# One hybrid transformer step on 8 cores: modulation products interleaved one by one with the position DFT, a one-column silu, and square sums folded on VectorE

### What does this kernel compute?

```python
ctx_mod = silu(c_ctx) @ w_ada + b_ada          # 6 x 1024 values; latent tokens use silu(c)
def _rmsnorm(x, g): return x * rsqrt(mean(x * x, axis=-1) + EPS) * g
def _layer(x, mod, ...):                       # D_MODEL = 1024, D_FF = 4096
    sh_m, sc_m, gt_m, sh_f, sc_f, gt_f = split(mod, 6)
    h = _rmsnorm(x, g_pre_mix) * (1 + sc_m) + sh_m
    q, k, v, g, lr_f, lr_b, u = split(h @ w_in, SPLITS)
    o = ...                                    # two gated linear attention scans, per-head norm, gate silu(g)
    y_fno = _fourier_mix(u)                    # real 2-D DFT over positions and channels
    y = concat(o, y_fno) @ w_out
    x = x + gt_m * _rmsnorm(y, g_post_mix)
    h = _rmsnorm(x, g_pre_mlp) * (1 + sc_f) + sh_f
    f = square(relu(h @ w_fc1)) @ w_fc2
    return x + gt_f * _rmsnorm(f, g_post_mlp), s_f, s_b
```

### What does the change do?

The silu tile is zeroed and written in one of its 32 columns. The 8 modulation products go behind the DFT blocks 0, 0, 1, 2, 3, 4, 5, 5 (before: 0, 0, 0, 1, 1, 2, 2, 3). The copy and the transposes of the row move from blocks 3 and 4 to blocks 5 and 6, and the sum of the token bound from block 5 to 7. ScalarE's scale of the own tokens moves from block 5 to 6. The product of the condition with its sigmoid goes ahead of VectorE's modulation operations. In the first norm, 1/D and EPS move from GpSimd to ScalarE. In the post norms VectorE adds the squares of three tiles of each of the first two banks, and TensorE sums 4 tiles, not 8. Two of the maxima of w1's second group move from ahead of the norm to behind the split of the MLP's input, and their sum on TensorE moves behind the second tile's last product.

```diff
--- before.py
+++ after.py
@@ -242,6 +242,7 @@
     s_xsum, s_wvsum, s_hsum, s_wsum = (sem(n) for n in ("s_xsum", "s_wvsum", "s_hsum", "s_wsum"))
     s_up, s_relu, s_f, s_dn, s_dl = (sem(n) for n in ("s_up", "s_relu", "s_f", "s_dn", "s_dl"))
     s_fin2 = sem("s_fin2")
+    s_ypre = sem("s_ypre")
 
     V, S, G = nc.vector, nc.scalar, nc.gpsimd
     one = cst[:, C_ONE:C_ONE + P]
@@ -365,8 +366,6 @@
 
         @block.gpsimd
         def _(pool):
-            own = Steps(pool, own_pool)
-
             def rstd(out, mean, exponent):
 
                 return G.tensor_tensor(out, mean, exponent, ALU.pow)
@@ -377,9 +376,7 @@
 
             for n in range(9):
                 if n >= 1:
-                    pool.wait_ge(s_tsq, n)
-                    own.did(G.tensor_scalar(ssq[:, n - 1:n], ssq[:, n - 1:n], 1.0 / D, EPS, ALU.mult, ALU.add))
-                    own.settle()
+                    pool.wait_ge(s_tsq, 2 * n)
                     rstd(rst[:, n - 1:n], ssq[:, n - 1:n], neg).then_inc(s_trs, 1)
 
             pool.wait_ge(s_own_in, 32)
@@ -408,8 +405,12 @@
 
             for n in range(8):
                 act.wait_ge(s_trow, 2 * n + 2)
-                S.activation(junk, x_all[:, ORDER[n], :], ACT.Square, accum_out=ssq[:, n:n + 1]).then_inc(s_tsq, 1)
-                act.wait_ge(s_tsq, n + 1)
+                S.activation(junk, x_all[:, ORDER[n], :], ACT.Square, scale=D ** -0.5,
+                             accum_out=ssq[:, n:n + 1]).then_inc(s_tsq, 1)
+                if n == 0:
+                    act.wait_ge(s_neg, 2)
+                act.wait_ge(s_tsq, 2 * n + 1)
+                S.activation(ssq[:, n:n + 1], ssq[:, n:n + 1], ACT.Identity, bias=eps).then_inc(s_tsq, 1)
                 if n == 1:
                     for dst, src in ((gn[:, :], a["gains"]), (bada[:, :], a["b_ada"]), (cst[:, 0:C_ID], a["consts"][:, 0:C_ID])):
                         S.dma_start(dst, src).then_inc(s_gb, 16)
@@ -429,11 +430,12 @@
             for k in range(KT):
                 act.wait_ge(s_dftp, k + 1)
                 S.activation(xcv[:, k], b[4 + k % 4][:, 0:2 * T], ACT.Copy).then_inc(s_xc, 1)
-                if k == 3:
-                    modulation_row()
+                if k == 1:
                     act.wait_ge(s_cond, 16)
                     S.activation(sig_row, cbc[:, :], ACT.Sigmoid).then_inc(s_sigr, 1)
                 elif k == 5:
+                    modulation_row()
+                elif k == 6:
                     act.wait_ge(s_am, 1)
                     act.wait_ge(s_hcp, 1)
                     for n in range(KT):
@@ -521,7 +523,6 @@
                 S.activation(w1_hi[g % 2][:, m], w1_view(g)[:, m], ACT.Copy, scale=w_scl[:, g:g + 1]).then_inc(s_whi, 1)
 
 
-            act.wait_ge(s_neg, 2)
             values(0)
             values(1)
             for n, x in enumerate((decf_, decb)):
@@ -639,6 +640,8 @@
                                        op1=ALU.mult, accum_out=mod[:, j:j + 1]).then_inc(s_ada, 1)
 
             V.memset(lr_own[2 * RANK:2 * RANK + 1, :], 1.0).then_inc(s_lr, 1)
+            own.did(V.memset(silu, 0.0))
+            own.settle()
 
 
 
@@ -680,17 +683,18 @@
                         fold_even(n // 2 - 2)
                 else:
                     dve.wait_ge(s_sig, 1)
-                    V.tensor_tensor(silu, cst[:, C_COND:C_COND + KT].unsqueeze(2).to_broadcast([P, KT, 32]),
-                                    sig_c.unsqueeze(2).to_broadcast([P, KT, 32]), ALU.mult).then_inc(s_silc, 1)
+                    V.tensor_tensor(silu[:, :, 0], cst[:, C_COND:C_COND + KT], sig_c, ALU.mult).then_inc(s_silc, 1)
             fold_even(2)
             normed(3)
             fold_odd(3)
             fold_even(3)
 
             dve.wait_ge(s_tev, 16)
-            dve.wait_ge(s_tsq, 8)
+            dve.wait_ge(s_tsq, 16)
             V.tensor_copy(ho[:, :, 0:T - P], x_oth[:, :, OWN0:OTH]).then_inc(s_hcp, 1)
 
+            dve.wait_ge(s_sigr, 1)
+            V.tensor_tensor(cbc[:, :], cbc[:, :], sig_row, ALU.mult).then_inc(s_silu, 1)
             dve.wait_ge(s_gb, 48)
             dve.wait_ge(s_adt, 1)
             own.did(V.tensor_tensor(mod[:, 0:ADA1].rearrange("p (j c) -> p j c", j=4),
@@ -717,8 +721,6 @@
                 if k == 2:
                     dve.wait_ge(s_xsum, 1)
                     scales_of(x_inv, x_scl, b[0][:, 0:1]).then_inc(s_xscl, 1)
-            dve.wait_ge(s_sigr, 1)
-            V.tensor_tensor(cbc[:, :], cbc[:, :], sig_row, ALU.mult).then_inc(s_silu, 1)
             dve.wait_ge(s_wk, 16)
             V.tensor_reduce(wk_max, C[:, 0:2304], AX_X, ALU.max, apply_absolute_value=True).then_inc(s_wkmx, 1)
             later = iter(range(ADA1, ADA))
@@ -988,6 +990,15 @@
             for p in range(GM):
                 split_lo(p)
 
+            def add_squares(first):
+
+                for i in range(2):
+                    dve.wait_ge(s_ysq, first + i)
+                    q = ysq[:, 3 * i:3 * i + 3]
+                    own.did(V.tensor_tensor(q[:, 0], q[:, 0], q[:, 1], ALU.add))
+                    own.settle()
+                    V.tensor_tensor(q[:, 0], q[:, 0], q[:, 2], ALU.add).then_inc(s_ypre, 1)
+
             def inverse_rms(n):
                 dve.wait_ge(s_yrs, n)
                 own.did(V.reciprocal(rs_own[:, :], rs_own[:, :]))
@@ -1006,12 +1017,12 @@
                         own.settle(but=int(i < parts))
                         V.tensor_tensor(xw[:, part], xw[:, part], y[:, part], ALU.add).then_inc(done, 1)
 
-            for p in range(3):
-                weights_max(1, p)
+            add_squares(1)
+            weights_max(1, 0)
             dve.wait_ge(s_wadd, 1)
             inverse_rms(1)
             add_normed(1, s_x1, KT // 2)
-            weights_max(1, 3)
+            weights_max(1, 1)
             inverse_rms(2)
 
             for k in range(KT):
@@ -1021,6 +1032,8 @@
                 dve.wait_ge(s_hhi, k + 1)
                 V.scalar_tensor_tensor(out=h_lo[:, k], in0=ho[:, k], scalar=h_sh[:, k:k + 1], in1=h_hi[:, k],
                                        op0=ALU.add, op1=ALU.subtract).then_inc(s_hlo, 1)
+            for p in range(2, GM):
+                weights_max(1, p)
             weights_scale(1)
             for m in range(MT):
                 dve.wait_ge(s_relu, m + 1)
@@ -1033,6 +1046,7 @@
                         weights_max(*divmod(p, GM))
                 if m % GM == GM - 1 and m // GM + 2 < NG:
                     weights_scale(m // GM + 2)
+            add_squares(8)
             inverse_rms(3)
             add_normed(2, s_fin2, 2)
 
@@ -1083,14 +1097,14 @@
                         i = mm(b[4 + k % 4][:, T * odd:T * odd + T], src[:, t, P * k:P * k + P], dftv[:, t, T * odd:T * odd + T],
                                t == 0, t == TT - 1)
                 i.then_inc(s_dftp, 1)
-                for n in ((0, 1, 2), (3, 4), (5, 6), (7,), (), (), (), ())[k]:
+                for n in ((0, 1), (2,), (3,), (4,), (5,), (6, 7), (), ())[k]:
                     modulation(n)
-                if k == 4:
+                if k == 6:
                     pe.wait_ge(s_ade, 1)
                     for c in range(4):
                         i = pe.transpose(b[3][:, P * c:P * c + P], ada_row[:, P * c:P * c + P], cst[:, C_ID:C_ID + P])
                     i.then_inc(s_adt, 1)
-                elif k == 5:
+                elif k == 7:
                     pe.wait_ge(s_xb, 1)
                     pe.wait_ge(s_gb, 48)
                     summed(b[0][:, 0:1], x_bound, s_xsum)
@@ -1300,6 +1314,16 @@
             weight_sums(0)
             pe.wait_ge(s_wog, 32)
 
+            def sums_of_banks(n, n_sq):
+
+                for i in range(2):
+                    pe.wait_ge(s_ypre, 2 * (n - 1) + i + 1)
+                    mm(b[3][:, 0:T], one, ysq[:, 3 * i], i == 0, False)
+                pe.wait_ge(s_ysq, n_sq)
+                for k in (6, 7):
+                    i = mm(b[3][:, 0:T], one, ysq[:, k], False, k == KT - 1)
+                i.then_inc(s_yss, 1)
+
             def square_sums(n, ks):
 
                 pe.wait_ge(s_ysq, n)
@@ -1315,8 +1339,7 @@
             pe.wait_ge(s_mix, 2)
             for n in range(KT):
                 mix_out(n, range(1, HEADS, 2)).then_inc(s_wop, 1)
-            for i in range(3):
-                square_sums(1 + i, range(3 * i, min(3 * i + 3, KT)))
+            sums_of_banks(1, 3)
 
             def keep_busy(n):
 
@@ -1364,10 +1387,11 @@
                     i = down_tile(m, n)
                 i.then_inc(s_dn, 1)
 
-            weight_sums(1)
             for m in range(3):
                 up_hi(m)
             for m in range(3):
+                if m == 2:
+                    weight_sums(1)
                 up_lo(m)
             for m in range(MT - 3):
                 if 1 <= m:
@@ -1386,9 +1410,7 @@
                         pe.wait_ge(s_f, m + 1)
                     i = down_tile(m, n)
                 i.then_inc(s_dl, 1)
-            square_sums(8, range(0, 3))
```

(3 more changed lines are left out.)

### What did one profiled run look like?

The page is one execution under the profiler, slowest core; times in us unless marked ns, Lnnn a source line. Parts: engine busy times, 40 slices in busy tenths (PEclk is TensorE's granted clock), DMA queues, the critical chain, the costliest instruction groups (busy, mean ns, idle before and its releaser), DMA issues.

```text
span 350.5 us, 6353 instructions; the slowest of 8 cores (346.9 to 350.5 us)
## 1 busy us (share of the span) xinstructions
PE 325.7 (93%) x2686; PEld 270.0 (77%) x2686; DVE 245.0 (70%) x414; ACT 143.7 (41%) x247; POOL 20.6 (6%) x25
## 2 busy tenths in 40 slices
PE   2797969999999999999999998899999999999991
PEld 0587548999887555455569995699999999999991
DVE  1798002999996579998849989688785957746104
ACT  1676003964750293440013674364252442524141
POOL 0333000000400008000000000000000000000000
PEclk9999998999999999999999999899999999999997
DMA  7999999699452678099987999404999875326101
GB/s 187 321 323 340 272 336 347 220 325 311 160 180 108 238 198 281 2 273 307 328 291 286 305 338 343 171 2 155 354 299 340 295 256 226 130 113 220 52 2 69
DMA packets 17024, 81.53 MB, mean 233 GB/s; under 512 B 1615, under 2 KB 2801, under 8 KB 14308
## 3 DMA queue, kind: packets, MB, share of 16 engines
q1 hardware_dynamic: 15728, 78.47, 66.4%
q10 hardware_dynamic: 1268, 2.66, 2.7%
HBM read 80.25 MB, written 0.87 MB: 231 GB/s over the span
## 4 chain that ended last, share of the span: by engine, by line
PE 75%; DMA 11%; DVE 8%; SPq 3%; ACT 1%; issue 1%; DVEq 0%
PE bank L1042 73%; DMA sb_R<-w_ada 11%; SPq L297 2%; DVE sb_E L930 1%; DVE sb_R L638 1%; DVE sb_B L976 1%; DVE sb_rs_own L993 1%; DVE sb_scales L913 1%; DVE sb_B L1003 1%; PE bank L1190 1%; ACT sb_dft L617 1%; SPq L292 0%; PE bank L1192 0%; ACT sb_E L521 0%; DVE sb_s L948 0%
## 5 line engine op out<-in xcount | busy, mean ns | idle before, releaser
L1042 PE MATMUL bank<-sb_dft,sb_E 128*128 128x148 f16 x768 | 57.5, 230 | 1.3 <-ACT sb_dft L617 0.9
L1042 PEld LDWEIGHTS bank<-sb_dft,sb_E 128*128 128x128 f16 x768 | 53.5, 99 | 3.2 <-ACT sb_dft L617 1.4
L638 DVE SCALAR_TENSOR_TENSOR sb_R<-sb_R,sb_cbc 128x1024 f32<-128x1024 f32 x32 | 40.1, 1296 | 3.3 <-DMA sb_R<-w_ada_t 3.3
L1042 PE MATMUL bank<-sb_qkg,sb_A 128*128 128x148 f32 x256 | 35.7, 293 | 0.0
L930 DVE SCALAR_TENSOR_TENSOR sb_E<-sb_A,sb_scales,sb_E 128x1024 f16<-128x1024 f32 x24 | 30.5, 1280 | 6.9 <-ACT sb_E L521 6.9
L1042 PE MATMUL bank<-sb_qkg,sb_B 128*128 128x148 f32 x256 | 35.0, 292 | 0.0
L1042 PE MATMUL bank<-sb_C,sb_A 128*128 128x128 f32 (+2 forms) x176 | 31.6, 328 | 3.4 <-DVE sb_C L658 2.9
L521 ACT ACTIVATE sb_E<-sb_A,sb_scales 128x1024 f16<-128x1024 f32 x24 | 27.1, 1140 | 18.2 <-DVE sb_scales L924 18.2
L1042 PEld LDWEIGHTS bank<-sb_qkg,sb_A 128*128 128x128 f32 x256 | 33.0, 190 | 0.0
L1042 PEld LDWEIGHTS bank<-sb_qkg,sb_B 128*128 128x128 f32 x256 | 32.9, 190 | 0.0
L622 ACT ACTIVATE sb_qkg<-bank,sb_scales 128x148 f32<-128x148 f32 x32 | 12.1, 380 | 44.2 <-PE bank L1042 44.2
(11 more groups left out here) (210 smaller groups left out, 495.3 us busy)
## 6 DMA issues: line engine op xcount, KB each, us to landing
sb_R<-w_ada_t SPq DMA_DIRECT2D x32, 512.0 KB, 5.4
sb_A<-w SPq DMA_DIRECT2D x6, 2048.0 KB, 9.7
sb_A<-w_fc SPq DMA_DIRECT2D x4, 2048.0 KB, 11.5
sb_B<-w_fc SPq DMA_DIRECT2D x4, 2048.0 KB, 10.5
sb_E<-w_ada SPq DMA_DIRECT2D x5, 1024.0 KB, 27.9
sb_R<-w SPq DMA_DIRECT2D x2, 2048.0 KB, 14.6
sb_A<-x_all SPq DMA_DIRECT2D x3, 1024.0 KB, 13.2
sb_R<-w_ada SPq DMA_DIRECT2D x2, 1024.0 KB, 37.5
```

The lines of the kernel that those rows point to most:

```text
L638: V.scalar_tensor_tensor(out=w, in0=w, scalar=1.0, in1=cbc[:, :], op0=ALU.mult, op1=ALU.mult, accum_out=mod[:, j:j + 1]).then_inc(s_ada, 1)
L1042: return pe.matmul(out, w, x, start=first, stop=last, skip_group_check=True)
```

### How long did it take before?

| what | value |
| --- | --- |
| median of 3 runs | 353.48 us (352.81 to 387.38) |
| the profiled execution's own time | 352.35 us |
| its span, first to last instruction, slowest core | 350.5 us (cores: 346.9 to 350.5) |
| TensorE matmul busy | 325.7 us (93%) |
| VectorE busy | 245.0 us (70%) |
| ScalarE busy | 143.7 us (41%) |
| HBM traffic over the span | 231 GB/s |

### What did the forecast say?

The prediction saw a different limit in each of three stretches, in the front TensorE's stalls and then VectorE: 353.5 - 1.9 (front) - 0.6 (output projection) + 1.0 (MLP start) - 0.95 (end) = 351.0 us, range 348.6 to 352.9.

### Faster or slower?

The edit cost 7.2% of the run time.

The kernel after takes 378.83 us (median of 4 executions, 378.60 to 378.89); the kernel before took 353.62 us beside it. The ratio is 1.0721, with a 95% interval of 1.0686 to 1.0756: 7% slower, where 351.0 us was predicted (348.6 to 352.9). One of the four executions of the kernel before took 387.38 us, and the ratio leaves it out. The profiled execution took 378.84 us; its eight cores spanned 350.3, 347.7, 376.8, 376.6, 347.2, 347.0, 376.7 and 377.0 us. So the loss is not on every core: cores come in pairs (0 and 1, 2 and 3, and so on), and some pairs end where the kernel before ended, others 26 us or more later. In five executions listed by core, one or two pairs were late each time, and not always the same ones.

The account below looks back on a forecast made before the run.

Parts of the forecast that it names:

- The front's gain: Front, to about 91 us: weight stalls go, VectorE's chain ends earlier; 0.7 + 1.2 = 1.9 us gained at w_v's maximum.
- The 58.2: Front: VectorE's first modulation operation moves only from 58.92 to about 58.2 us, counted as 0.7 us gained.
- The other term: Front: VectorE's chain up to w_v's maximum loses the 1.22 us sigmoid product, which goes into idle time; 1.2 us gained.
- TensorE carries it on, as it hardly waits until 189 us: After w_v's maximum, about 91 us: TensorE keeps the 1.9 us gained, since it hardly waits until 189 us.
- The prediction's slower case: One DFT block left behind the transposes: projections wait for modulation, MLP start and clock lose more than forecast; 355.5 us.
- Output projection: VectorE, until 212.71 us: one maximum and four short additions replace three maxima (3.46 us); about 0.6 us gained.
- MLP start: Two maxima and their sum come before the MLP's first square at 228.10 us; square and first down product about 1.0 us later.
- The last sums: Kernel end: of 2.18 us after the last down product, only the last bank's two sums stay behind; about 0.95 us gained.
- the forecast 0.55 us: Parts after the front together: 0.6 us gained at the output projection, 1.0 lost at MLP start, 0.95 gained at the end.

### Why was the prediction wrong?

The main cause: with the modulation products spread and the transposes of the modulation row two DFT blocks later, TensorE reaches the sum over w_k's maximum 2.54 us before VectorE has the maximum, and after this wait some pairs of neighbouring cores run TensorE at a granted clock of 0.81 from about 75 to 235 us, which costs 160 x 0.19 = 30 us on the slowest core (377.0 us beside 347.0 on a core that kept its clock). With nine extra matmuls in the wait and nothing else changed, the kernel took 351.98 us (median of ten executions, one of which had a pair at 0.81 and took 379.05); with a wait of 2.98 us added at the same place of the old kernel, three of six executions took 381 to 386 us.

- **The front's gain: right in size, one term by luck.** Forecast was that the stalls on the modulation weights go, that VectorE's first modulation operation comes at 58.2 us instead of 58.92, and that 1.9 us are won at the maximum of w_v. In the traced execution of the changed kernel the stalls are gone on all eight cores. The 58.2 does not follow from the prediction's own terms: 4.6 us of stalls gone and 4.4 us of two DFT blocks more leave 0.2 us, not 0.7. Nor does one core against another settle it: the operation came between 56.85 and 59.60 us on the cores of the kernel before (mean 58.39) and between 57.76 and 58.34 after (mean 58.04). The other term is shown: from this operation to the end of the maximum of w_v VectorE took 31.8 us on every core before, and 30.64 on cores 4 and 5 after, 1.1 us less for the product that was moved away (forecast 1.2). With the wait filled, the changed kernel took 351.98 us, and with the old order of the front put back, 353.89: 1.9 us between them. Beside the kernel before (354.00) the whole change with the wait filled was worth 2.0 us by the medians (ratio 0.9938), where 2.45 was forecast.
- **The step that failed: "TensorE carries it on, as it hardly waits until 189 us".** That TensorE hardly waited was read from the old profile, in which TensorE itself was late. The change moved TensorE's arrival at the sum from 69.1 to 64.7 us, by 4.4 us, and VectorE's maximum of w_k only from 68.85 to 67.15, by 1.7 us. The prediction had both numbers in hand (4.6 us of stalls gone on one engine, 1.9 us on the other) and did not put them against each other. The order of the work sets the wait: behind the transposes there is one DFT block left instead of three, so TensorE gets from their end to the sum in 6.4 us (10.3 before), while VectorE needs 8.8 us (9.9 before) from its first modulation operation to the maximum. That is why the wait was 2.53 or 2.54 us on all eight cores, and why, with the wait filled, stalls of 1.0 to 2.1 us on the last modulation weights on three cores left it as it was. The prediction's slower case came near: with one DFT block left behind the transposes it had the projections wait. They did not wait, the sum behind them did.
- **The price of that wait.** A wait that is later absorbed costs nothing of itself: on a core at full clock TensorE summed w_v's maximum at 88.70 us, with VectorE's maximum ready at 88.58. What costs is the clock after it. The prediction counted the clock only as one DFT block at half speed (3.83 us instead of 2.28) and in its slower case 4.5 us in all; measured are 25.2 us over the kernel before. The Trainium skill's page "TensorE: Matmul & The Clock Gate", under "Seeing it yourself", warns of a peak-current limiter that takes a die to 13/16 of the clock (81.2%) once three of its cores run dense matmuls, and holds it while the load lasts. The 0.81 agrees; whether it is this limiter no run shows. The rest does not agree: here pairs of cores fell, not dies, TensorE worked from 34 to 64 us on all eight cores at a clock of 1.00, and on core 7 from 250 to 345 us, with TensorE as busy as ever, the mean clock was 0.97 or more.
- **Output projection, MLP start and end: right in size, the end not in its reason.** On cores at full clock the reciprocal after the projection came 0.6 us earlier (209.95 us on core 5, 210.56 on core 3 of before, whose maximum of w_v ended at the same time within 0.1 us). The MLP's first square came 0.5 us later (225.18 and 224.64), so 1.1 us were lost in between (forecast 1.0). The last sums gave 0.74 us back (1.44 us instead of 2.18, forecast 0.95), but the sums of four tiles stand behind the last down product, not of two as the prediction had it. With only these parts and the silu changed the kernel took 353.89 us beside 354.00, ratio 1.0004 with an interval of 0.3% on either side, into which the forecast 0.55 us fits.
- **What stays open.** What it is about this wait that brings the 0.81. Its length alone is not enough: in the trace of the kernel before, TensorE waited 1.95 to 3.17 us for modulation weights on seven of the eight cores, these waits ending between 49 and 51 us, and no core fell to 0.81. The new wait ends between 66.6 and 67.2 us on all eight cores, counted from each core's first instruction, and other work stands before and behind it; these were not tried apart. Open too is why one pair falls to 0.81 and another not, after the same wait. A fall to half clock doesn't decide it: on core 0 of the kernel after the clock fell to half (0.59 from 68 to 72 us) and then stood at 1.00 from 80 to 205 us. Nor is it settled why some pair ran slow in all executions with the spread schedule (five of the whole change, six with the order of the front alone changed) and in only three of six when the wait was added to the old one.

### What carries over to other kernels?

When a change moves work of one engine ahead of a hand-over to a slower one, add up what is left for it to do behind the hand-over until it needs the answer, and put it against what the other needs (here 6.4 us against 8.8): the difference is a wait, even where stalls were removed elsewhere. Look at the granted clock of every core before looking for lost work: when some cores of one program end on time and others 30 us late, what their clock did can tell more than the instruction list. A wait of some 2.5 us of TensorE in the middle of dense work on all cores can be worth filling (not every one: waits of 2 to 3 us near 50 us went without the low clock here), even with matmuls whose results are thrown away (351.98 us instead of 378.83).

### What did the runs show of the hardware?

- A third level of TensorE's granted clock, 0.81, held by both cores of a pair for about 160 us (75 to 235 us on core 7), beginning within some 10 us of the restart after a wait of 2.5 to 3.0 us. In one execution of the kernel with the front alone changed it cost more: spans of 399.7 to 406.7 us on four cores.
- Which pairs fall changes from execution to execution, and now and then one falls without such a wait: in 1 of 19 executions of the kernel before and 1 of 10 of the kernel with the wait filled.
- With the wait filled TensorE did more work, and no pair stood at the low clock in nine of ten executions: not the amount of work but the break in it went with the lower clock. Breaks of 1.95 to 3.17 us near 50 us in the kernel before went without it.
